# Final norm in the residual's buffers, output by tile, and ScalarE seeds in the second MLP's last tiles

**Profile.** One profiled execution on the slowest core, in us unless ns is written; L12 is line 12 of the kernel. 1 busy time (PEld: TensorE's weight loads), 2 busy tenths in 40 slices (PEclk: granted clock), 3 DMA queues, 4 the chain that ended last, 5 costly groups with the idle time before them and its releaser, 6 DMA issues.

```text
span 1357.9 us, 20764 instructions; the slowest of 8 cores (1353.2 to 1357.9 us)
## 1 busy us (share of the span) xinstructions
PE 1315.8 (97%) x6727; PEld 626.0 (46%) x6727; DVE 1004.2 (74%) x1638; ACT 758.8 (56%) x1269; POOL 96.4 (7%) x154
## 2 busy tenths in 40 slices
PE   4999999899999999999999999999999999999996
PEld 2555654444444444444444444444444444444445
DVE  2766668899687677676678789889777676677688
ACT  2667677897661652733767445543752733733753
POOL 3100001200000000000000000000000000000031
PEclk9999999899999999999999999999999999999999
DMA  9852429660022222223225132360122222223218
GB/s 256 177 145 70 110 56 190 193 170 0 1 47 47 47 41 39 46 47 61 49 78 134 23 63 42 61 163 1 32 47 34 45 47 47 48 36 58 47 32 233
DMA packets 30218, 103.99 MB, mean 77 GB/s; under 512 B 3888, under 2 KB 6304, under 8 KB 26912
## 3 DMA queue, kind: packets, MB, share of 16 engines
q0 software_dynamic: 16928, 58.99, 23.9%
q1 hardware_dynamic: 12496, 43.11, 10.2%
q10 hardware_dynamic: 688, 0.56, 0.1%
HBM read 131.63 MB, written 12.70 MB: 106 GB/s over the span
## 4 chain that ended last, share of the span: by engine, by line
PE 92%; DMA 3%; DVE 2%; issue 1%; ACT 1%; SPq 0%; POOL 0%; DVEq 0%; ACTq 0%; POOLq 0%
PE psum L402 92%; DMA arena<-wv 2%; DVE arena L420 1%; DVE arena L423 1%; DMA arena<-arena 1%; DMA outT<-arena 1%; DMA arena<-scr 0%; ACT arena L415 0%; SPq L436 0%; ACT arena L430 0%; DVE arena L432 0%; POOL arena L436 0%; ACT psum L415 0%; ACT arena L647 0%; DVE psum L420 0%
## 5 line engine op out<-in xcount | busy, mean ns | idle before, releaser
L402 PE MATMUL psum<-arena 128*128 128x512 bf16 (+5 forms) x6727 | 1315.8, 363 | 31.6 <-DMA arena<-cst 13.0
L402 PEld LDWEIGHTS psum<-arena 128*128 128x128 bf16 (+1 forms) x6727 | 626.0, 101 | 721.2 <-issue 78.4
L420 DVE TENSOR_TENSOR arena<-arena,psum 128x512 f32<-128x512 f32 (+2 forms) x340 | 232.0, 696 | 77.2 <-PE psum L402 71.9
L1120 DVE TENSOR_TENSOR arena<-arena 128x512 bf16<-128x512 bf16 (+1 forms) x444 | 222.2, 527 | 16.5 <-DMA arena<-win 4.8
L415 ACT ACTIVATE arena<-psum 128x512 bf16<-128x512 f32 (+2 forms) x284 | 185.5, 668 | 79.5 <-PE psum L402 69.1
L420 DVE TENSOR_TENSOR arena<-arena 128x512 f32<-128x512 f32 (+4 forms) x215 | 182.0, 872 | 29.0 <-ACT arena L415 10.4
L415 ACT ACTIVATE psum<-psum 128x512 f32<-128x512 f32 x144 | 84.0, 584 | 201.4 <-PE psum L402 193.3
L420 DVE TENSOR_TENSOR psum<-arena,psum 128x512 f32<-128x512 f32 x144 | 100.1, 695 | 121.8 <-PE psum L402 120.8
L423 DVE SCALAR_TENSOR_TENSOR arena<-arena 128x512 bf16<-128x512 f32 (+4 forms) x210 | 156.5, 789 | 21.0 <-ACT arena L415 19.6
L430 ACT COPY arena<-psum 128x512 f32<-128x512 f32 (+1 forms) x177 | 105.0, 595 | 118.0 <-PE psum L402 114.2
L430 ACT CAST arena<-psum 128x512 bf16<-128x512 f32 (+2 forms) x132 | 81.3, 620 | 68.6 <-PE psum L402 67.2
(11 more groups left out here) (28 smaller groups left out, 112.2 us busy)
## 6 DMA issues: line engine op xcount, KB each, us to landing
arena<-wup POOLq DMA_DIRECT2D x32, 512.0 KB, 6.3
arena<-wdn POOLq DMA_DIRECT2D x32, 512.0 KB, 6.2
arena<-xT SPq DMA_DIRECT2D x8, 1024.0 KB, 24.6
arena<-arena SPq DMA_DIRECT2D x30, 256.0 KB, 3.7
arena<-scr SPq DMA_DIRECT2D x28, 256.0 KB, 5.3
arena<-xT POOLq DMA_DIRECT2D x6, 1024.0 KB, 12.7
arena<-win POOLq DMA_DIRECT2D x12, 512.0 KB, 6.3
outT<-arena SPq DMA_DIRECT2D x12, 512.0 KB, 6.1
```

The source lines that it names most:

```text
L402: i = e.matmul(o, lhsT=l, rhs=r, start=s0, stop=s1, skip_group_check=True)
L420: return p.op(eng, lambda e: e.tensor_tensor(out=out, in0=in0, in1=in1, op=op), R, W, cost)
L1120: alts = [(e_, lambda e: e.tensor_tensor(out=out[0], in0=a[0], in1=b[0], op=op), c_dve(n, True) if e_ == "dve" else 0.25 + 0.002 * n) for ...
```

**Starting point.**

- time, median of 3 runs: 1359.91 us
- fastest run: 1359.69 us
- the profiled execution's own time: 1359.46 us
- span of its slowest core (core 3): 1357.9 us
- spans of all cores: 1353.2 to 1357.9 us
- TensorE busy in the span: 1315.8 us (97%)
- VectorE busy: 1004.2 us (74%)
- ScalarE busy: 758.8 us (56%)
- GpSimd busy: 96.4 us (7%)
- chain of waits, share of TensorE: 92%

**Reference program.**

```python
def rms_norm(x, g):
    y = x * lax.rsqrt(jnp.mean(x * x, axis=-1, keepdims=True) + EPS)
    return y * g

def sq_relu_mlp(h, w_up, w_down):          # 1024 -> 4096 -> 1024
    a = jax.nn.relu(h @ w_up)
    return (a * a) @ w_down

for i in range(2):
    x = x + mixer[i](rms_norm(x, norm_mix[i]))   # 0: dilated attention, 1: gated short convolution
    x = x + sq_relu_mlp(rms_norm(x, norm_mlp[i]), w_up[i], w_down[i])
return rms_norm(x, final_norm)
```

**Modification.** The final norm multiplies in place, in the residual's buffers, and the stores read from there; the six staging buffers and their reuse are gone, and each store has a semaphore of its own. The output in device memory is laid out by tile, as the input is: in one store, the two blocks of a partition lie next to each other (4 KB for a whole tile) and no longer in rows of all 2048 positions (2 KB each); the host puts the parts in order. In the plain tiles of the second MLP (tile 2, and both halves of tile 3) ScalarE seeds the PSUM banks of the even blocks with the residual and copies the sums back, so 12 additions leave VectorE, and 24 copies come to ScalarE. `OUT_AFTER` names a value that stays 11.

```diff
--- before.py
+++ after.py
@@ -49,8 +49,9 @@
 WIN_W = 13568
 HS_PRI = 0
 HOT = (2200, 9200, 6700)
-BY_ACT = [[(2, 0), (2, 1), (3, 0), (3, 1)], [], [(2, 1), (1, 0), (3, 1), (3, 0), (2, 0)]]
+BY_ACT = [[(2, 0), (2, 1), (3, 0), (3, 1)], [], [(2, 1), (1, 0), (3, 1), (3, 0), (2, 0)], [(2, 0), (3.0, 0), (3.5, 0)]]
 FIN_W = 512
+OUT_AFTER = 11
 OPEN = (2, 2)
 WO_AFTER = 4
 WQ_AFTER = True
@@ -357,9 +358,9 @@
     wout_d = din("wout", [1024, 1024])
     scr_d = nc.dram_tensor("scr", [4, 2, 2048], BF16, kind="Internal").ap()
     xs_d = nc.dram_tensor("xs", [4, 128, 2048], F32, kind="Internal").ap()
-    out_d = nc.dram_tensor("outT", [1024, T], F32, kind="ExternalOutput").ap()
+    out_d = nc.dram_tensor("outT", [4, 128, 4096], F32, kind="ExternalOutput").ap()
     xv = xT_d.rearrange("n p (c t) -> n p c t", c=8)
-    ov = out_d.rearrange("(c p) t -> p c t", p=128)
+    ov = out_d.rearrange("n p (c t) -> n p c t", c=8)
 
     with ExitStack() as st:
         arena = st.enter_context(nc.sbuf_tensor("arena", [128, U_END], BF16))
@@ -1041,18 +1042,18 @@
                         DMA("pool", o, xv[tt][:, c:c + m, :], [], w, "xr%d" % nxr[0], 0, m << 18)
                     nxr[0], c, off, k = nxr[0] + 1, c + m, off + 1024 * m, k - m
 
-        def seed_x(k, tt, c, b):
-
-            if (tt, c % 2) not in BY_ACT[k]:
+        def seed_x(k, tt, c, b, lo=0, n=512):
+
+            if (tt + lo / 512, c % 2) not in BY_ACT[k]:
                 return False
-            xa, xr = xs(tt, c, 0, 512)
-            ACT(PS(b), xa, AF.Copy, [xr], [PR(b)], 512, scale=1.0, ps=False)
+            xa, xr = xs(tt, c, lo, n)
+            ACT(PS(b, 0, n), xa, AF.Copy, [xr], [PR(b)], n, scale=1.0, ps=False)
             return True
 
         def add_x(tt, c, lo, n, b, seeded=False):
             xa, xr = xs(tt, c, lo, n)
             if seeded:
-                ACT(xa, PS(b), AF.Copy, [PR(b)], [xr], 512, scale=1.0)
+                ACT(xa, PS(b, 0, n), AF.Copy, [PR(b)], [xr], n, scale=1.0)
                 return
             TT("dve", xa, xa, PS(b, 0, n), ALU.add, [xr, PR(b)], [xr], n)
 
@@ -1102,7 +1103,7 @@
 
 
         def norm_x(gidx, tt, lo, n, fn):
-            norm_tile(gidx, lambda c: xs(tt, c, lo, n), tt * 512 + lo, n, main.next(), fn, on_pe=gidx != 4 or tt > 0, after=11)
+            norm_tile(gidx, lambda c: xs(tt, c, lo, n), tt * 512 + lo, n, main.next(), fn, on_pe=gidx != 4 or tt > 0, after=OUT_AFTER if gidx == 4 else 11)
 
 
 
@@ -1326,7 +1327,7 @@
                     p.pri = pri + 10 + 10 * k
                     for oc in range(8):
                         b, i = main.next(), oc % 2
-                        seed = l == 0 and seed_x(0, tt, oc, b)
+                        seed = seed_x((0, 3)[l], tt, oc, b, lo, n)
                         W = W4[oc // 2]
                         mms, rr = [], [r for x in (A11, A12, A21, A22) for r in W.at[x][1]]
                         for kp in range(4):
@@ -1486,23 +1487,27 @@
 
 
 
-        ost = [B(H_E + 2048 * i, 2048, True) for i in range(6)]
-        oi = [0]
+        pend = {}
 
         def norm_to_out(gidx, c, lo, n, src, nb_):
-            k, h = oi[0] // 2 % 6, oi[0] % 2
-            oi[0] += 1
-            o, r_ = ost[k].ap[:, h * n:h * n + n], ost[k].r(h * n, h * n + n)
+            tt = lo // 512
+            o, r_ = src
             g = sm.ap[:, S_GN + gidx * 8 + c:S_GN + gidx * 8 + c + 1]
             if lo < 1024 and c in (1, 2, 5):
-                ACT(o, src[0], AF.Copy, [src[1], sm.r()], [r_], n, scale=g, ps=False)
+                ACT(o, o, AF.Copy, [r_, sm.r()], [r_], n, scale=g, ps=False)
                 TT("pool", o, o, nb_.ap[:, 0:n], ALU.mult, [r_, nb_.r(0, n)], [r_], n)
             else:
-                STT(o, src[0], g, nb_.ap[:, 0:n], ALU.mult, ALU.mult, [src[1], sm.r(), nb_.r(0, n)], [r_], n)
-            if h:
-                DMA("act" if lo >= 1792 and c in (5, 7) else "sp", ov[:, c - 1:c + 1, lo:lo + n],
-                    ost[k].ap[:, 0:2 * n].rearrange("p (c t) -> p c t", c=2), [ost[k].r(0, 2 * n)], [],
-                    ("p%d" if lo >= 1792 and c in (5, 7) else "o%d") % k, nfill(("p%d" if lo >= 1792 and c in (5, 7) else "o%d") % k), 256 * n * 4)
+                STT(o, o, g, nb_.ap[:, 0:n], ALU.mult, ALU.mult, [r_, sm.r(), nb_.r(0, n)], [r_], n)
+            if pend.setdefault((lo, c // 2), c) == c:
+                return
+            c -= c % 2
+            a, b = X[tt][c], X[tt][c + 1]
+            x0 = lo - 512 * tt
+            assert b.off == a.off + 1024
+            src2 = arena[:, a.off:a.off + 2048].bitcast(F32).rearrange("p (c t) -> p c t", c=2)[:, :, x0:x0 + n]
+            on_act = lo >= 1792 and c in (4, 6)
+            DMA("act" if on_act else "sp", ov[tt][:, c:c + 2, x0:x0 + n], src2, [a.r(x0, x0 + n), b.r(x0, x0 + n)], [],
+                "o%d%d" % (lo // 256, c // 2), 0, 256 * n * 4)
 
         mlp(1, 30000, [(2, 0, 512), (3, 0, 256), (3, 256, 256)], lambda tt, lo, n: norm_x(4, tt, lo, n, norm_to_out))
         p.emit(nc, st)
@@ -1605,7 +1610,7 @@
         m["xT"][0] = x[b][:512].reshape(2, 256, 8, 128).transpose(3, 0, 2, 1).reshape(128, 4096)
         in_maps.append(m)
     res = run_bass_kernel_spmd(nc, in_maps, core_ids=list(range(n_cores)))
-    out = np.stack([np.ascontiguousarray(r["outT"].T) for r in res.results], axis=0)
+    out = np.stack([np.ascontiguousarray(r["outT"].reshape(4, 128, 8, 512).transpose(0, 3, 2, 1)).reshape(T, 1024) for r in res.results], axis=0)
     return out.astype(np.float32)
```

**After the run.** The kernel needs nearly the same time, 0.16% less.

The changed kernel takes 1357.46 us (median of 21 runs; 1360.02 us for the kernel before in the same runs). The ratio is 0.9984, 95% interval 0.9977 to 0.9990: 2.2 us less, between 1.4 and 3.1. It is clear of noise and far under 2%.

A forecast was written before the change was run, and what follows sets the result against it. TensorE was taken to bound all but the end, where VectorE is late. From a gain of 2.1 us, perhaps 0.7 more, and a DMA limit of 1.6, it took 2.4: 1357.5 us, range 1354.5 to 1360.5.

The forecast's parts named there:

- TensorE sets the time up to there: Before the last 40 of 1358 us: TensorE bounds, no matmul is removed; only the 10.7 us behind its end can be won.
- VectorE's backlog is gone when the last factor is ready: Behind TensorE's end: eight multiplications at 0.41 us follow the factor at 1348.5, ending at 1351.8 instead of 1353.87; gain 2.1 us.
- The change takes half of the additions off VectorE and the staging buffers away: Last 30 us: 12 additions, worth about 5 us, leave VectorE; without staging buffers its 0.94 us wait for a store goes.
- Fewer additions ahead of the last sum of squares: VectorE ahead of the final norm's last sum of squares: perhaps 0.7 us more gain, as an estimate.
- The DMA engines limit the gain to 1.6 us: Stores from 1350 on: 1.88 MB took 8 us at 235 GB/s, would take 6.4 us at 296 GB/s.
- larger pieces help a little: Output stores of whole tiles: pieces of 4 KB instead of 2 KB may help a little; no size given.
- The way to the other side: TensorE waits for all twelve seeds on ScalarE, 6.7 us in all, and gains nothing: about 1366.6 us; no chance of its own.

**Why the prediction was right.**

**Outcome and main cause.** Forecast were 1357.5 us and a gain of 2.4; measured were 1357.46 us and a ratio of 0.9984 (0.9977 to 0.9990), a gain of 2.2 us. The gain lies entirely behind TensorE's last matmul: there the eight cores took 10.17 us on average before and 8.18 after, while TensorE's stretch ahead of it (43.08 and 43.00 us from a marker just ahead of the changed stage) stayed the same. The main cause is that VectorE, behind that matmul, lost its waits for staging buffers and eight final multiplications of the half tile before: its last multiplication came 4.44 us after the matmul and no longer 6.26, which is 1.82 of the 1.99 us. In-place multiplication and seeds together do that: with the output put back into rows, and these two kept, it was 4.44 us too, on every core, with no wait for a store. The rest, under 0.2 us, is the last store. The layout's share is not settled. With the layout alone the time behind the last matmul was 9.42 us, 0.75 less, since the shorter stores take the waits away too. To the changed kernel it adds only through the last stores: 1.19 us between the profiled executions in rows and by tile, and 0.4 us by the ratios over all runs (0.9987 and 0.9984), which is within the noise.

**TensorE sets the time up to there, and the gain is behind it.** Right, as above.

**VectorE's backlog is gone when the last factor is ready, only eight multiplications remain, a gain of 2.1 us.** Right, to the size. After the change VectorE's last eight took 3.25 us, to 1350.83, 3.35 us behind the factor. Before, on the slowest core, VectorE ended at 1353.87 us, 5.36 behind it: 2.0 us less. As a mean of the cores VectorE's end moved by 1.8 us against the last matmul (6.26 to 4.44), since the waits were shorter on other cores, and two of the eight had none to lose.

**The change takes half of the additions off VectorE and the staging buffers away, and with these the wait and the backlog.** Right for the two together, and too simple for each by itself. Together they did it without the layout's help, as said above. But the wait also goes without touching the buffers, once the stores are short: with the six buffers put back in the changed kernel no core waited for a store, and with the layout alone VectorE didn't on any. And the queue does not go with fewer additions alone: with seeds alone, with the layout and seeds but staging buffers, and in place by tile without seeds, VectorE took 5.4 us or more from the last matmul on, against 4.44 with both. What the forecast left out is the order of VectorE's instructions, fixed when the kernel is built. In place by tile without seeds VectorE stood idle for 1.1 us between its last additions, the last from 1347.36 us on, while eight multiplications, whose factor had been ready since 1343.09 us, stayed behind them. That it is also the order, with the reuse of the buffers counted in, that keeps the queue with seeds and staging buffers is argued from the trace; no run changed the order alone.

**Fewer additions ahead of the last sum of squares give 0.7 us more.** Wrong: TensorE's last matmul, which closes that sum, moved by 0.08 us (43.08 to 43.00). Only the very last addition (0.42 us) and one square stand between TensorE's product and that matmul; the others ran beside TensorE's work.

**The DMA engines limit the gain to 1.6 us, and larger pieces help a little.** The limit did not hold for the changed kernel: the end became 1.99 us shorter in the profiled execution. The bound took the 296 GB/s of before and the same work for the DMA engines for granted; but with the layout by tile the same bytes took 45.8% of their time in the last 46 us and no longer 58.4% (means of the cores; 46.2 and 64.4% on the slowest), and they had slack at the end (a share of 0.59 from the last matmul on, against 0.86 before). With the output put back into rows the limit shows, but its size is not settled: the end was 0.80 us shorter than before in one profiled execution, with 3.15 to 6.89 us by core from the last multiplication to the end of the span, and the time 1.8 us shorter by the ratio (0.9987, 0.9977 to 0.9996). Larger pieces did not bring the end forward: with pieces of 2 KB inside the tile's own region it was as early (8.08 us).

**From these terms to 2.4 us.** That the forecast came within 0.2 us of the measured gain is partly luck. It was picked between 2.1 + 0.7 and a limit of 1.6, and neither the 0.7 nor the limit came; and the interval of the gain, 1.4 to 3.1 us, would fit any of the three.

**The way to the other side, TensorE waiting for the seeds.** Didn't come: 43.00 us to the last matmul with seeds, 43.17 without in the same kernel. ScalarE was far enough ahead: on the slowest core the last seed was written by 1338.4 us, and its sum was copied back from 1344.17 on.

**What to carry to other kernels.**

At the end of a kernel that one engine bounds, count what stands in the other engines' fixed queues behind its last instruction: here eight multiplications of an earlier tile, which put the last one off by 0.97 us and could run beside TensorE. Ask why they stand there, because of load, a wait or the planned order: in place without seeds VectorE was idle for 1.1 us while they were ready. Before taking a staging buffer away, look at how long its store takes and where it writes: the waits went with the layout of the output alone, and also with in-place multiplication and seeds in the old layout. And when several small parts act on one end, measure the end from a marker just ahead of it, on all cores, and check it against the mean core span over many runs: where stores queue, one execution can mislead, here in rows by some 0.6 us as it seems.

**What the runs showed of the hardware.**

How long a store took depended on the size of its pieces, on where it writes in device memory, and on the core, with all eight cores storing at once. In the kernels that multiply in place, half tiles of 256 KB in 1 KB pieces took 2.9 to 7.8 us by core (medians; mean 5.4) when partitions lie 8 KB apart in rows of all positions, 2.8 to 3.6 (3.0) when they lie 16 KB apart in the tile's own 2 MB with the two blocks of a store 8 KB apart, and 2.2 to 2.6 (2.4) with them side by side. Whole tiles of 512 KB took 3.8 to 7.6 us (6.1) in rows, 4.5 to 6.2 (5.2) in 2 KB pieces inside the tile, and 2.8 to 4.1 (3.5) in 4 KB pieces. Rows were not slow everywhere: before the change, with staging buffers, two cores took 3.7 and 3.8 us for a whole tile in rows and 2.9 and 3.0 for a half. What sets those cores apart was not found. The spread over the cores went with the places: with rows, in the changed kernel, the last stores held the end for 3.15 to 6.89 us by core, by tile for 3.40 to 4.65. The half tiles' stores may also be shorter because fewer others are still under way ahead of them; that wasn't separated. All of this is one profiled execution of each kernel.

The Trainium skill, "DMA: Bandwidth & Descriptors", section "Latency and other measured facts", states that copies between tensors in device memory slow down when the partitions' rows lie a large power of two apart, and advises padding or laying tiles out contiguously; its figures begin at a pitch of 512 KiB. The direction of its advice agrees with these runs (64.0% of the DMA engines' time with rows, 45.8% by tile, means of the cores), but these are stores, at pitches of 8 and 16 KB, which its figures don't cover, and both of these are powers of two; so the cause that it suggests isn't shown here.
